# Query and key projections of three attentions: three 256-column matmuls per weight tile become one of 512 columns and one of 256, with the small half added on VectorE

### What is the reference?

```python
# first block
h = h + stick_breaking_attention(rms_norm(h, g), w_sb_in, w_sb_out)   # q, k, v = split(h @ w_in); 16 heads
h = h + squared_relu_mlp(rms_norm(h, g), w_up, w_down)
h = h + retention(rms_norm(h, g), w_ret_in, w_ret_out)                # q, k, v, g; q and k rotated; 4 heads
h = h + squared_relu_mlp(rms_norm(h, g), w_up, w_down)
x = rms_norm(h, g_final)
# second block
x = x + gla_mixer(rmsnorm(x, g), ...)                                 # q, k, v, r, a_low; 4 heads, decayed
x = x + conv_ffn(rmsnorm(x, g), ...)
x = x + nsa_mixer(rmsnorm(x, g), ...)
x = x + conv_ffn(rmsnorm(x, g), ...)
out = rmsnorm(x, norm_final)
```

### What was edited?

All 20 units of queries and keys (8 of stick-breaking attention, 8 of retention, 4 of GLA) go from `transposed` to `wide`, in pairs of PSUM banks. For each unit ScalarE copies the second half of both banks to SBUF (`small_half`), VectorE adds the first half to the copy (`joined`) and then scales or rotates the sum as before. New semaphores carry this, and the order of ScalarE's work is set as below. In `residual` the sum of the third quarter goes ahead of the fourth group of tiles of the first half of the tokens.

```diff
             sb_first(G_SB, (0, 1))
-            transposed(G_SB + 2, 2)
-            transposed(G_SB + 3, 3, mid=lambda: spread(0, 4))
-            pe.wait_ge(sb_v_in, 1)
-            transposed(G_SB + 4, 0, mid=lambda: sb_z_(0))
+            wide(G_SB + 2, 2)
+            wide(G_SB + 3, 4, mid=lambda: spread(0, 6))
             pe.wait_ge(sb_v_in, 2)
-            transposed(G_SB + 5, 1)
+            wide(G_SB + 4, 0, mid=lambda: sb_z_(0))
+            pe.wait_ge(qk_freed, FREED_OF["sb"] + 1)
+            wide(G_SB + 5, 2)
             sb_next(0)
-            transposed(G_SB + 6, 2, mid=lambda: sb_av(0))
+            pe.wait_ge(qk_freed, FREED_OF["sb"] + 3)
+            wide(G_SB + 6, 0, mid=lambda: sb_av(0))
...
             for u in range(8):
+                if u == 2:
+                    pe.wait_ge(ret_vg, 2)
+                if u == 3:
+                    pe.wait_ge(scale_ready, SCALE_OF[2] + 1)
                 if u >= 4:
-                    pe.wait_ge(ret_freed, u - 3)
-                transposed(G_RET + 2 + u, 4 + u % 4)
+                    pe.wait_ge(qk_freed, FREED_OF["ret"] + u - 3)
+                wide(G_RET + 2 + u, rt_pair[u % 4][0])
...
+            wide(G_GLA + 2, gl_pair[0], mid=lambda: spread(5))
+            pe.wait_ge(scale_ready, SCALE_OF[5] + 1)
+            wide(G_GLA + 3, gl_pair[1], mid=gla_logits)
+            pe.wait_ge(gla_vr, 2)
+            wide(G_GLA + 4, gl_pair[2])
+            pe.wait_ge(qk_freed, FREED_OF["gla"] + 1)
+            wide(G_GLA + 5, gl_pair[3], mid=lambda: gla_level_(0, 0))
...
+            def small_half(u, g, b, dst, used):
+                act.wait_ge(done, g + 1)
+                if u >= 2:
+                    act.wait_ge(used, u - 1)
+                A(dst[:, u % 2, :].rearrange("p (a t) -> p a t", t=T), ps[:, b:b + 2, T:2 * T], ACT.Copy).then_inc(small_in, 1)
...
-            for g in range(1, 3):
-                refill(G_SB + g)
+            refill(G_SB + 1)
+            sb_small_(0)
+            refill(G_SB + 2)
...
+            sb_small_(1)
             sb_sigmoids(0)
             refill(G_SB + 3)
+            sb_small_(2)
             refill(G_SB + 4)
-            act.wait_ge(done, G_SB + 6)
+            sb_small_(3)
             hi_half(2 * (G_SB + 9))
             for p in range(6):
...
                 sb_hi(p)
+                if 6 + p in sb_piece:
+                    sb_small_(sb_piece.index(6 + p))
                 refill(G_SB + 6 + p)
...
+            def joined(stage, u, b, dst):
+                dve.wait_ge(small_in, SMALL_OF[stage] + u + 1)
+                v = dst[:, u % 2, :]
+                o = v.rearrange("p (a t) -> p a t", t=T)
+                V.tensor_tensor(o, ps[:, b:b + 2, 0:T], o, ALU.add).then_inc(qk_freed, 1)
+                dve.wait_ge(qk_freed, FREED_OF[stage] + u + 1)
+                return v
...
-                tiles(following, 0)
+                tiles(following, 0, part=(0, 1, 2))
                 if not early:
                     residual_part(n, g, 1, 0)
+                tiles(following, 0, part=(3,))
...
             def sb_unit(j):
-                g, b = ((2, 2), (3, 3), (4, 0), (5, 1), (6, 2), (7, 3), (10, 2), (11, 4))[j]
-                dve.wait_ge(done, G_SB + g + 1)
-                u = j // 2
-                scaled((sb_k if j % 2 else sb_q)[:, 2 * u:2 * u + 2, :], ps[:, b, :], scale, 1.0 if j % 2 else 0.125)\
+                u, v = j // 2, joined("sb", j, sb_pair[j], sb_small)
+                scaled((sb_k if j % 2 else sb_q)[:, 2 * u:2 * u + 2, :], v, scale, 1.0 if j % 2 else 0.125)\
                     .then_inc(sb_qk, 1)
```

More of the change, by code:

```diff
@@ L135, in build @@
         sb_at = [region(11520 + 768 * s, 2, 384) for s in range(2)]
+        sb_small = region(13056, 2, 512)
+        sb_pair = (2, 4, 0, 2, 0, 2, 2, 4)
+        sb_piece = (2, 3, 4, 5, 6, 7, 10, 11)
         rt_q, rt_k = region(0, KT, T), region(2048, KT, T)
@@ L141, in build @@
         rt_decay = region(15872, DECAY)
+        rt_small = region(8192, 2, 512)
+        rt_pair = ((4, 5), (6, 7), (0, 1), (2, 3))
         rt_p_hi, rt_p_lo = (y[:, :, :].rearrange("p a t -> p (a t)")[:, 0:384 + D] for y in (y_hi, y_lo))
@@ L153, in build @@
         gl_junk = region(12800, 2, T)
+        gl_small = region(13312, 2, 512)
+        gl_pair = (5, 2, 0, 5)
         gl_o = [[5, 6], [4, 7]]
@@ L276, in build @@
         GAIN_OF = {0: 0, 1: 1, 2: 2, 3: 3, 5: 4, 6: 5, 7: 6, "7b": 7, 8: 8}
-        sb_qk, ret_freed, gla_qk = sem("sb_qk"), sem("ret_freed"), sem("gla_qk")
+        sb_qk, qk_freed, gla_qk = sem("sb_qk"), sem("qk_freed"), sem("gla_qk")
         sb_v_in, ret_vg, gla_vr = sem("sb_values"), sem("ret_values_gates"), sem("gla_values_gates")
@@ L284, in build @@
         nsa_gate_scaled = sem("nsa_gates_scaled")
+        ret_rotated = sem("ret_rotated")
+        small_in = sem("small_half_copied")
+        SMALL_OF = {"sb": 0, "mlp": (8, 16 + 2 * MLP_C), "ret": 8 + 2 * MLP_C, "gla": 16 + 4 * MLP_C, "ffn": 20 + 4 * MLP_C}
+        FREED_OF = {"sb": 0, "ret": 8, "gla": 16}
         sb_z = sem("sb_z")
@@ L368, in build @@
         nsa_oT_lo = sem("nsa_oT_lo")
-        mlp_s = (sem("mlp_freed"), sem("mlp_hidden"), sem("mlp_hi"), sem("mlp_square"), sem("mlp_small"))
+        mlp_s = (sem("mlp_freed"), sem("mlp_hidden"), sem("mlp_hi"), sem("mlp_square"), small_in)
         ffn_s = (sem("ffn_freed"), sem("ffn_hidden"), sem("ffn_base"), sem("ffn_tap"), sem("ffn_conv"),
@@ L444, in _ @@
                 a, b = rt_c[:, u % 2, :], rt_n[:, u % 2, :]
-                pool.wait_ge(ret_freed, u + 1)
+                pool.wait_ge(ret_rotated, u + 1)
                 gp.tensor_tensor(v[:, 0, :], a[:, 0:T], b[:, T:2 * T], ALU.subtract)
@@ L850, in _ @@
             sb_first(G_SB, (0, 1))
-            transposed(G_SB + 2, 2)
-            transposed(G_SB + 3, 3, mid=lambda: spread(0, 4))
-            pe.wait_ge(sb_v_in, 1)
-            transposed(G_SB + 4, 0, mid=lambda: sb_z_(0))
+            wide(G_SB + 2, 2)
+            wide(G_SB + 3, 4, mid=lambda: spread(0, 6))
             pe.wait_ge(sb_v_in, 2)
-            transposed(G_SB + 5, 1)
+            wide(G_SB + 4, 0, mid=lambda: sb_z_(0))
+            pe.wait_ge(qk_freed, FREED_OF["sb"] + 1)
+            wide(G_SB + 5, 2)
             sb_next(0)
-            transposed(G_SB + 6, 2, mid=lambda: sb_av(0))
+            pe.wait_ge(qk_freed, FREED_OF["sb"] + 3)
+            wide(G_SB + 6, 0, mid=lambda: sb_av(0))
             sb_next(1)
-            transposed(G_SB + 7, 3, mid=lambda: sb_av(1))
+            pe.wait_ge(qk_freed, FREED_OF["sb"] + 4)
+            wide(G_SB + 7, 2, mid=lambda: sb_av(1))
             sb_next(2)
@@ L864, in sb_between @@
                 sb_next(3)
-            natural(G_SB + 8, (0, 1), ((sb_qk, 3), (sb_qk, 4)),
+            natural(G_SB + 8, (0, 1), ((qk_freed, FREED_OF["sb"] + 5), None),
                     then={(0, 0): lambda: sb_av(2), (0, 1): sb_between, (1, 0): lambda: sb_av(3)})
             sb_next(4)
-            pe.wait_ge(sb_qk, 5)
-            transposed(G_SB + 10, 2, mid=lambda: sb_av(4))
+            pe.wait_ge(qk_freed, FREED_OF["sb"] + 6)
+            wide(G_SB + 10, 2, mid=lambda: sb_av(4))
             sb_next(5)
             pe.wait_ge(sb_out_copied, 5)
-            transposed(G_SB + 11, 4, mid=lambda: sb_av(5))
-            pe.wait_ge(sb_qk, 7)
+            wide(G_SB + 11, 4, mid=lambda: sb_av(5))
+            pe.wait_ge(qk_freed, FREED_OF["sb"] + 7)
             pe.wait_ge(sb_v_in, 4)
@@ L944, in _ @@
                 natural(G_RET + 8 + 2 * c, (4 + m % 4, 5 + m % 4),
-                        [(ret_freed, 5 + m + t) if m < 4 else (ret_vg, m + t - 1) for t in range(TT)], then=then)
+                        [(qk_freed, FREED_OF["ret"] + 4 + c) if c < 3 else (ret_vg, m + t - 1) for t in range(TT)], then=then)
                 if c == 3:
@@ L1041, in _ @@
             r.then_inc(gla_small_proj, 1)
[L1042 to L1047, removed]
+            wide(G_GLA + 2, gl_pair[0], mid=lambda: spread(5))
[5 more added lines that the diff above has]
+            wide(G_GLA + 5, gl_pair[3], mid=lambda: gla_level_(0, 0))
             gla_level_(0, 1)
-            natural(G_GLA + 6, (0, 1), ((gla_vr, 1), (gla_vr, 2)),
+            natural(G_GLA + 6, (0, 1), ((qk_freed, FREED_OF["gla"] + 3), None),
                     then={(0, 0): gla_both(2, 0), (0, 1): gla_both(3, 1), (1, 0): gla_both(4, 2), (1, 1): gla_both(5, 3)})
-            natural(G_GLA + 8, (5, 6), ((gla_qk, 3), (gla_qk, 4)),
+            natural(G_GLA + 8, (5, 6), ((qk_freed, FREED_OF["gla"] + 4), None),
                     then={(0, 0): gla_both(6, 4), (0, 1): gla_both(7, 5), (1, 0): gla_both(8, 6),
@@ L1449, in _, with sb_small_ @@
             act.wait_ge(scale_done, 1)
-            A(scale, ps[:, 4, 0:T], ACT.Copy).then_inc(scale_ready, 1)
-            for g in range(1, 3):
-                refill(G_SB + g)
+            A(scale, ps[:, 6, 0:T], ACT.Copy).then_inc(scale_ready, 1)
+            def sb_small_(u):
```

(25 more changed lines are left out.)

### What did one profiled run look like?

One profiled execution on the slowest core, in us unless ns is written; L12 is line 12 of the kernel. 1 busy time (PEld: TensorE's weight loads), 2 busy tenths in 40 slices (PEclk: granted clock), 3 DMA queues, 4 the chain that ended last, 5 costly groups with the idle time before them and its releaser, 6 DMA issues.

```text
span 1328.7 us, 20797 instructions
## 1 busy us (share of the span) xinstructions
PE 1312.7 (99%) x7581; PEld 1128.5 (85%) x7581; DVE 969.2 (73%) x1503; ACT 750.9 (57%) x1210; POOL 124.2 (9%) x123
## 2 busy tenths in 40 slices
PE   9999999999999999999999999999999999999998
PEld 8987888889988888888889888888889877888886
DVE  5767765657746657665668769998868975799885
ACT  6645554536345546454566347666657755676663
POOL 0101000002500100000001310000003233000000
PEclk9999999999999999999999999999999999999999
DMA  7535756565653464656555345566555422456661
GB/s 260 189 129 194 233 175 212 171 210 166 191 190 128 157 224 157 222 172 208 175 160 190 128 160 175 190 206 190 190 155 194 159 65 66 151 174 212 194 192 58
DMA packets 64023, 231.62 MB, mean 174 GB/s; under 512 B 7104, under 2 KB 7360, under 8 KB 63936
## 3 DMA queue, kind: packets, MB, share of 16 engines
q1 hardware_dynamic: 62208, 224.42, 52.1%
q10 hardware_dynamic: 1728, 6.00, 1.3%
HBM read 229.34 MB, written 1.05 MB: 173 GB/s over the span
## 4 chain that ended last, share of the span: by engine, by line
PE 86%; DVE 9%; ACT 3%; issue 1%; POOL 0%; POOLq 0%; DVEq 0%
PE ps L580 18%; PE ps L633 17%; PE ps L582 17%; PE ps L581 17%; PE ps L641 9%; DVE w_lo L1830 3%; DVE x_both L1850 1%; PE ps L1002 1%; DVE arena L2428 1%; PE ps L1194 1%; ACT w_hi L1300 1%; PE ps L552 1%; DVE arena L1997 1%; DVE arena L2002 1%; PE ps L1163 1%
## 5 line engine op out<-in xcount | busy, mean ns | idle before, releaser
L1830 DVE TENSOR_TENSOR w_lo<-ring,w_hi 128x1024 fp32r<-128x1024 f32 x423 | 517.9, 1256 | 132.9 <-ACT w_hi L1300 132.8
L1300 ACT ACTIVATE w_hi<-ring 128x1024 fp32r<-128x1024 f32 x423 | 431.8, 1054 | 183.3 <-PE ps L582 147.7
L633 PE MATMUL ps<-x_both,w_hi 128*128 128x512 f32 x1216 | 293.6, 392 | 1.7 <-DVE arena L1984 1.2
L633 PEld LDWEIGHTS ps<-x_both,w_hi 128*128 128x128 f32 x1216 | 223.4, 188 | 48.2 <-DVE arena L1984 2.1
L580 PE MATMUL ps<-w_hi,y_hi 128*128 128x512 f32 x560 | 220.3, 393 | 0.4 <-DVE y_lo L1882 0.4
L581 PE MATMUL ps<-w_lo,y_hi 128*128 128x512 f32 x560 | 218.3, 390 | 0.0
L582 PE MATMUL ps<-w_hi,y_lo 128*128 128x512 f32 x560 | 218.1, 390 | 0.0
L641 PEld LDWEIGHTS ps<-x_both,w_lo 128*128 128x128 f32 x1216 | 157.5, 191 | 7.0
L641 PE MATMUL ps<-x_both,w_lo 128*128 128x256 f32 x1216 | 159.6, 283 | 0.0
L582 PEld LDWEIGHTS ps<-w_hi,y_lo 128*128 128x128 f32 x560 | 105.1, 188 | 22.3
L580 PEld LDWEIGHTS ps<-w_hi,y_hi 128*128 128x128 f32 x560 | 105.3, 188 | 21.9 <-issue 0.8
(11 more groups left out here) (242 smaller groups left out, 1523.1 us busy)
## 6 DMA issues: line engine op xcount, KB each, us to landing
ring<-ws SPq DMA_DIRECT2D x424, 512.0 KB, 4.8
tab<-tables ACTq DMA_DIRECT2D x3, 572.0 KB, 5.9
rowg<-rows ACTq DMA_DIRECT2D x3, 512.0 KB, 5.8
h<-x SPq DMA_DIRECT2D x4, 256.0 KB, 6.0
out<-arena SPq DMA_DIRECT2D x4, 256.0 KB, 2.2
arena<-decay ACTq DMA_DIRECT2D x1, 768.0 KB, 9.3
sm<-small ACTq DMA_DIRECT2D x1, 642.0 KB, 4.8
arena<-narrow ACTq DMA_DIRECT2D x1, 512.0 KB, 6.8
```

Source lines behind the costliest of these rows:

```text
L633: mm(ps[:, b + j, :], w_hi[:, s, c:c + P], x_both[:, k, :, :], start=k == 0, stop=False, skip_group_check=True)
L1300: A(w_hi[:, q // 2 % RING, c:c + HALF], ring[:, q % RAW, :], ACT.Copy).then_inc(hi_ready, 1)
L1830: V.tensor_tensor(w_lo[:, g % RING, v], ring[:, q % RAW, :], w_hi[:, g % RING, v].bitcast(F32), ALU.subtract).then_inc(lo_ready, 1)
```

### How fast was the old version?

| | before |
|---|---|
| median of three runs | 1330.83 us |
| the profiled execution's own time | 1330.41 us |
| its span in the profile | 1328.7 us |
| TensorE matmul busy | 1312.7 us (99%) |
| VectorE busy | 969.2 us (73%) |
| ScalarE busy | 750.9 us (57%) |
| GpSimd busy | 124.2 us (9%) |
| granted TensorE clock | 0.999 |

### Faster or slower?

The kernel needs nearly the same time, 0.44% more.

The change made the kernel slower: median 1337.30 us of six runs (1333.70 to 1338.75) against 1330.66 us (1330.49 to 1330.84), a ratio of 1.0044 with a 95% interval of 1.0034 to 1.0055.

| run of the changed kernel, us | 1333.70 | 1335.34 | 1337.06 | 1337.54 | 1337.58 | 1338.75 |
|---|---|---|---|---|---|---|
| mean granted clock | 0.999 | 0.998 | 0.996 | 0.997 | 0.996 | 0.995 |

A forecast was written before the change was run, and what follows sets the result against it. The prediction took TensorE to bound the kernel, busy 1312.7 of 1328.7 us. Its terms, -4.5 + 4 + 5, made it about 4.5 us slower: 1335 us, range 1327.5 to 1340.5.

The forecast's parts named there:

- 4 + 5 less eight units: Stick-breaking attention: 4 us stall at first scores plus 5 us of output matmul waits, less the saving of its wide units.
- The wait for the first scores: Stick-breaking attention: second unit's copy queues behind a DMA-waiting conversion; scores at about 38.9 instead of 34.7, 4 us stall.
- The output matmuls: Stick-breaking attention, later units: 0.6 us more ScalarE, 1.05 us less cover; waits of 0.5 to 1.4 us, five places, 5 us.
- The sum: Whole kernel: TensorE's instruction stream shortens, new waits are put into it; -4.5 + 4 + 5, about 4.5 us slower.
- The gain of the wide units: All three attentions: a query or key unit takes 5.53 us instead of 5.75; twenty save about 4.3 us.
- Retention: Its units, with four bank pairs in rotation, should keep their 1.8 us saving.
- GLA: Its units about break even, because its chain of levels waits a little.
- The moved third quarter: Residual sums ahead of the norms: moving the third quarter's sum earlier may save some 0.3 us.
- The strongest way to the other side: ScalarE and VectorE reach new work without queueing; stalls about 1.5 us in all, time 1328 us; no separate chance given.

### Why was the prediction right, and where its terms were off?

The forecast was slower, 1335 us with a range of 1327.5 to 1340.5; measured were 1337.3. The direction and the main cause were right; that the size came out so near is partly luck, since terms that were off in both directions made up for each other. In the profiled execution stick-breaking attention lost 7.53 us where the forecast's terms give 7.3 (4 + 5 less eight units), but its waits grew by about 2 us less than said (3.40 us for 4 and 3.5 for 5), and a low clock that was not foreseen cost 1.5 us.

**Main cause.** The loss lies in stick-breaking attention (+7.53 us in the profiled execution), in waits of TensorE that came from where the added ScalarE copies and VectorE additions were queued and from where the output matmuls were put; the added work as such does fit. With that attention alone put back to narrow matmuls the kernel took 1328.75 us, 8.5 less than with the whole change. With all wide units kept, but the first two copies ahead of the weight conversions and four output matmuls behind 16 instead of 8 wide matmuls, it took 1328.18 us, 9.1 less. Where nothing waited for it the added work cost next to nothing: retention, with the same copies and additions, became 1.59 us shorter.

**The wait for the first scores** was said to be 4 us, because the second unit's copy stands behind a conversion that waits for DMA. It was 3.40 us (scores at 38.37 us, forecast 38.9), and the copy did stand there, from 36.29 us. When the second unit was put ahead of weight work on both engines, the wait fell to 0.35 us, but 2.5 us of that came back as a wait of the first output matmuls, since low weights came later and with them the next transfers: the time fell only to 1335.18 us. With ScalarE's copies first, VectorE's order as it was and the output matmuls later, both waits were short (0.91 us for the first scores, 0.3 for the outputs). So the first wait was queueing, and by the traces VectorE's part of the queue fed the weight stream; the new ScalarE order was not run without the later outputs.

**The output matmuls** were said to wait 0.5 to 1.4 us in five places, 5 us in all. They waited 0.22, 1.19, 0.28, 1.84 and 0.78 us, 4.3 in all and 3.5 more than before. The reason given, 0.6 us more on ScalarE and 1.05 us less cover, is borne out by giving more cover: with the output matmuls behind 16 wide matmuls of the unit instead of 8 (3.7 us instead of 1.8) they waited 0.3 us in all, and the kernel took 1332.21 us. That is more cover than was lost, so the run does not tell the copy's share from the lost cover's.

**The step that was missing** is TensorE's clock. The sum took a wait to cost its own length. After the 3.40 us wait the granted clock was 0.50 from 39 to 41 us and 0.66 on the mean up to 43; from the start of the scores to the end of that unit it took 6.27 us (44.64 - 38.37), against 4.73 (40.64 - 35.91) in the run where the wait was 0.91 us and the clock stayed at 1.00: 1.5 us more. Other runs had more of it: the mean clock of the six runs goes from 0.999 to 0.995, their times from 1333.70 to 1338.75 us; 0.004 of 1335 us is 5.3 us, about the 5.05 by which they scatter (an estimate). The median is 2 us above the profiled run's 1335.34. With most of the wait filled by 14 matmuls of ones, and the scores no earlier, the 8 wide matmuls behind them took 1.96 us instead of 3.29. The median went from 1337.3 to 1334.9 us, in which the intervals of the two overlap. The fastest run, 1333.7 us at 0.999, shows about what the time would be without this term: an estimate, and below the forecast.

**The gain of the wide units**, 4.3 us for twenty, was a little too high: a wide unit takes 5.57 us in retention (350.75 - 345.18), not 5.53, which makes 0.18 per unit and 3.6 us. Retention's 1.59 us, 0.20 per unit, were forecast as 1.8. GLA, said to break even, lost 1.11 us: two groups of its level matmuls wait 0.49 and 0.63 us, the second of them, by the trace, where VectorE now has an addition in front of the next level's queries. In the other kernels with this change GLA lost 1.13 to 1.82 us; no run took that apart.

**The moved third quarter** was sized at 0.3 us; the six norms behind which it stands became 2.08 us shorter, 0.31 to 0.40 each. The trace before records two waits there of 0.18 us, about the size that was forecast. In the other norms TensorE also stood until the sum was there (it ended at 499.05 us, the transpositions started at 499.11), but the modelled ends of the matmuls covered most of the gap. The move was not run alone; the six stretches are shorter by 0.3 to 0.4 us in every run that carries it.

The sum for this attention in the profiled execution, 3.40 + 1.5 + 3.5 for the waits and the clock less 8 x 0.2 for the units, is 6.8 us of 7.53. The recorded idle time may hide the other 0.7: read from starts, the wait for the first scores is 3.56 us (38.37 less 32.97 and 1.84 for 8 matmuls), 0.16 more than recorded, and there are five more waits than before. The strongest way to the other side, stalls of about 1.5 us in all and a time of 1328 us, is nearly what the kernel with the copies first and the outputs later did (1.5 us of waits in this attention's scores, transpositions and outputs, 1328.18 us).

### What carries over to other kernels?

When a shorter instruction stream also moves work to other engines, look at each chain that runs beside it: the cover it had (here 2.9 us of matmuls became 1.8) and what stands ahead of the new work in each engine's order. A copy placed behind a conversion that waits for a transfer inherits that transfer's wait; but what is moved ahead of weight work delays the next transfers, so try one engine's order at a time and look where the wait went. Small gaps of a pipelined engine are better read from starts at landmarks than from its recorded idle time.

### What did the runs show of the hardware?

- A wait of TensorE can cost more than its length: after 3.40 us the granted clock was at its lower level, 0.50, and 8 wide matmuls took 3.29 us instead of 1.84; after a wait of 2.75 us in another kernel it was at 0.50 too. After a wait of 1.84 us it fell in the profiled execution of the kernel with 14 matmuls of ones, and not in that of the changed kernel, which has the same wait. The changed kernel scattered over 5.05 us and the one with the later outputs, which keeps the first wait, over 4.0; the one before the change over 1.54 us in 21 runs.
- A matmul of plain fp32 operands (the ones) of 128 columns is recorded as two instructions: 24 made 48 of 0.115 us each, 14 made 28 in 3.29 us. The matmuls of a unit, whose operands are rounded first, are recorded as one each.
- A wide matmul's starts are 228 ns apart (3.65 us for 16, 345.18 to 348.83) and those of 256 columns 120 ns (1.92 us for 16): one of 512 is 12 ns shorter than two of 256, which is all that the wide form saves per weight tile. The Trainium skill's page "TensorE: Matmul & The Clock Gate" (section "Wait — 56ns, not 53.3ns?") gives 215.7 ns for back-to-back matmuls of 512 columns at full clock; here it is 228, and the measurement decides.
